# A decoder trunk on one core: turned tiles copied ahead of the exponentials, and the attention output gathered in pairs during the last parts

**Profiler page.** One profiled execution on the slowest core, in us unless ns is written; L12 is line 12 of the kernel. 1 busy time (PEld: TensorE's weight loads), 2 busy tenths in 40 slices (PEclk: granted clock), 3 DMA queues, 4 the chain that ended last, 5 costly groups with the idle time before them and its releaser, 6 DMA issues. The chain is left out here.

```text
span 2499.0 us, 51195 instructions
## 1 busy us (share of the span) xinstructions
PE 2430.0 (97%) x20548; PEld 2273.1 (91%) x20548; DVE 1568.3 (63%) x2030; ACT 1070.2 (43%) x1271; POOL 93.9 (4%) x180
## 2 busy tenths in 40 slices
PE   7999999898999999999999999999999999999996
PEld 6788862577999999999999999999999999999996
DVE  6777778566676455455456687758654554554656
ACT  3333321344465354354344445445643543543543
POOL 0000014130000000000000010000000000000000
PEclk9999999898999999999999999999999999999998
DMA  9888659786555555555544564444445455454551
GB/s 396 311 311 313 225 179 311 237 284 250 181 198 201 205 209 194 184 207 198 208 178 176 185 223 169 157 174 172 173 181 184 171 184 179 174 184 176 178 185 68
DMA packets 102829, 516.77 MB, mean 207 GB/s; under 512 B 13072, under 2 KB 29520, under 8 KB 56496
## 3 DMA queue, kind: packets, MB, share of 16 engines
q1 hardware_dynamic: 91728, 467.90, 52.2%
q0 software_dynamic: 10976, 47.11, 5.5%
HBM read 508.57 MB, written 18.95 MB: 211 GB/s over the span
## 5 line engine op out<-in xcount | busy, mean ns | idle before, releaser
L1499 DVE TENSOR_TENSOR wlo<-wraw,whi 128x2048 fp32r<-128x2048 f32 x356 | 815.3, 2290 | 596.5 <-ACT whi L1030 596.1
L1030 ACT ACTIVATE whi<-wraw 128x2048 fp32r<-128x2048 f32 x356 | 681.9, 1916 | 1038.8 <-PE psa L434 1033.0
L432 PE MATMUL psa<-xhi,whi 128*128 128x266 f32 (+1 forms) x3632 | 1047.1, 288 | 16.4 <-DVE wlo L1499 14.7
L433 PE MATMUL psa<-xlo,whi 128*128 128x266 f32 (+1 forms) x3632 | 1039.3, 286 | 0.0
L434 PE MATMUL psa<-xhi,wlo 128*128 128x266 f32 (+1 forms) x3632 | 1038.1, 286 | 0.0
L432 PEld LDWEIGHTS psa<-xhi,whi 128*128 128x128 f32 x3632 | 687.5, 189 | 49.7 <-issue 29.9
L433 PEld LDWEIGHTS psa<-xlo,whi 128*128 128x128 f32 x3632 | 688.2, 189 | 0.2
L434 PEld LDWEIGHTS psa<-xhi,wlo 128*128 128x128 f32 x3632 | 685.8, 189 | 0.0
L434 PE MATMUL psa<-hhi,wlo 128*128 128x264 f32 x2048 | 581.4, 284 | 0.0
L433 PE MATMUL psa<-hlo,whi 128*128 128x264 f32 x2048 | 581.3, 284 | 0.0
L432 PE MATMUL psa<-hhi,whi 128*128 128x264 f32 x2048 | 580.9, 284 | 0.0
(11 more groups left out here) (395 smaller groups left out, 1373.8 us busy)
## 6 DMA issues: line engine op xcount, KB each, us to landing
wraw<-in_w SPq DMA_DIRECT2D x356, 1024.0 KB, 4.8
page<-in_cmp SPq DMA_DIRECT2D x128, 384.0 KB, 4.9
kbuf<-in_selk SPq DMA_DIRECT2D x64, 192.0 KB, 3.9
kbuf<-in_selk POOLq DMA_DIRECT2D x64, 192.0 KB, 3.9
vbuf<-in_selv SPq DMA_DIRECT2D x64, 192.0 KB, 3.9
vbuf<-in_selv POOLq DMA_DIRECT2D x64, 192.0 KB, 4.0
o_win<-in_win POOLq DMA_DIRECT2D x8, 1533.0 KB, 8.3
kbuf<-in_wink SPq DMA_DIRECT2D x8, 768.0 KB, 4.6
```

The costliest lines, as they stand in the source:

```text
L432: mm(out, wh, hi[:, k, 0:w], start=(k == 0), stop=False)
L433: mm(out, wh, lo[:, k, 0:w], start=False, stop=False)
L1030: A(whi[:, p % 2, :], wraw[:, p, :], ACT.Copy).then_inc(s.hi_ready, 1)
L1499: V.tensor_tensor(wlo[:, p % 2, :], wraw[:, p, :], whi[:, p % 2, :].bitcast(F32), ALU.subtract).then_inc(s.lo_ready, 1)
```

**Starting point.**

| | us |
|---|---|
| median of three runs | 2505.98 |
| lowest, highest | 2499.68, 2505.99 |
| the profiled execution's own time | 2500.82 |
| its span | 2499.0 |
| TensorE matmul busy | 2430.0 (97%) |
| VectorE busy | 1568.3 (63%) |
| ScalarE busy | 1070.2 (43%) |

**Computes.**

```python
o = gates[:, :, 0, :, None] * o_cmp + gates[:, :, 1, :, None] * o_sel + gates[:, :, 2, :, None] * o_win
cat = jnp.concatenate([o.reshape(B, S, ATT_W), conv_out], axis=-1)
return cat @ w_out
...
def conv_module(u_ext, conv_w, conv_b, ln_g, ln_b):
    y = lax.conv_general_dilated(...) + conv_b
    return jax.nn.silu(layer_norm(y, ln_g, ln_b))
...
def masked_softmax(s, mask):
    s = jnp.where(mask, s.astype(jnp.float32), NEG)
    m = jnp.max(s, axis=-1, keepdims=True)
    p = jnp.where(mask, jnp.exp(s - m), 0.0)
    return p / jnp.maximum(jnp.sum(p, axis=-1, keepdims=True), 1e-30)
```

**Modification.**

1. ScalarE, in each step of the parts: the copies of turned tiles (exponentials, keys, queries, window weights) come ahead of the exponentials of the step, not behind them.
2. The convolution's norm: the four tiles are scaled in steps 16, 18, 19 and 20, not all in step 16; the sigmoids move from step 17 to step 20, the products with them from step 18 to steps 21 and 22.
3. The gather: TensorE turns `otok` in pairs of 128-column tiles (four transposes into one bank). Pairs 0 to 3 are turned in steps 19, 20, 21 and 24, and pairs 4 and 5 after the last part. ScalarE and VectorE split straight from PSUM, 512 columns an instruction, without the copy to `stage`. The eight sampled tokens' columns of all twelve tiles go through one bank and one instruction each. `orow` is finished in step 24 and not behind the last part. The first group of the output projection starts its first piece when four of the sixteen tiles are counted ready, and each further piece at four more.

```diff
@@ TensorE
+            def turn_pair(m, bank, done):
+                pe.wait_ge(s.otok_done, done)
+                for k in range(2):
+                    for t in range(2):
+                        c = 128 * (2 * m + k)
+                        last = nc.tensor.transpose(bank[:, 256 * k + 128 * t:256 * k + 128 * t + 128], otok[t][:, c:c + 128], ident)
+                last.then_inc(s.cat_tr, 1)
...
+                if i == 19:
+                    pe.wait_ge(s.o_half, 3)
+                    turn_pair(0, psm[:, 3, :], 1)
+                if i == 20:
+                    pe.wait_ge(s.conv_y, 5)
+                    turn_pair(1, psa[:, 0, :], 1)
+                if i == 21:
+                    pe.wait_ge(s.cat_src, 1)
+                    turn_pair(2, psm[:, 3, :], 1)
+                if i == 24:
+                    pe.wait_ge(s.cat_src, 3)
+                    turn_pair(3, psm[:, 3, :], 2)
                 if i >= 2:
                     outputs(i - 2, events[i - 2])
-            pe.wait_ge(s.o_read, 32)
             pe.wait_ge(s.o_row, 1)
-            for k in range(12):
-                if k >= 2:
-                    pe.wait_ge(s.cat_src, k - 1)
-                bank = 1 + k % 2
-                for t in range(2):
-                    nc.tensor.transpose(psm[:, bank, 128 * t:128 * t + 128], otok[t][:, 128 * k:128 * k + 128], ident)
+            pe.wait_ge(s.t_cp, flips["n"])
+            for k in range(3):
                 for c in range(0, 128, 32):
                     head, d = divmod(128 * k + c, HD)
-                    p = 32 * (head // HPG) + head % HPG
-                    last = mm(psm[c:c + 32, bank, SEQ:NT], orow[:, d:d + 32], ident[:, p:p + 29:4], start=True, stop=True)
-                last.then_inc(s.cat_tr, 1)
+                    pick = bass.AP(ident.tensor, ident.offset + head, [list(ident.ap[0]), [32, 4], [4, 8]])
+                    last = mm(psm[c:c + 32, 1, 32 * k:32 * k + 32], orow[:, d:d + 32], pick, start=True, stop=True)
+            last.then_inc(s.cat_tr, 1)
+            pe.wait_ge(s.o_read, 32)
+            turn_pair(4, psm[:, 2, :], 3)
+            turn_pair(5, psm[:, 0, :], 3)
+            pe.wait_ge(s.cat_src, 3)
...
-            group(G_EOUT, xhi, xlo, (s.x_ready, 20, 32))
+            group(G_EOUT, xhi, xlo, (s.x_ready, 16))
@@ ScalarE
+            def pair_high(m, bank, turned):
+                act.wait_ge(s.cat_tr, turned)
+                A(xhi[:, 2 * m:2 * m + 2, 0:SEQ], bank.rearrange("p (k n) -> p k n", k=2), ACT.Copy).then_inc(s.cat_hi, 1)
             for i in range(25):
+                (flip_copy of part i-1, keys_copy, queries_copy and flip_copy of ptw: moved here)
                 if i < 24:
                     (exponentials of part i)
...
-                (flip_copy of part i-1, keys_copy, queries_copy and flip_copy of ptw)
...
-                if i == 17:
+                if i in (19, 20, 21):
+                    pair_high(i - 19, psa[:, 0, :] if i == 20 else psm[:, 3, :], i - 18)
+                if i == 20:
                     for n in range(4):
                         act.wait_ge(s.conv_y, 4 + n + 1)
                         A(hg[:, n, :], stage[:, n, :], ACT.Sigmoid).then_inc(s.conv_sig, 1)
...
-            for i in range(4):
-                A(xhi[:, 12 + i, 0:NT], stage[:, i, :], ACT.Copy).then_inc(s.cat_hi, 1)
-            for i in range(12):
-                cat_high(i, i)
-                if i == 3:
-                    act.wait_ge(s.pv_mm, 32)
-                    split(G_EOUT, 0)
+            A(xhi[:, 12:16, 0:NT], stage[:], ACT.Copy).then_inc(s.cat_hi, 1)
+            act.wait_ge(s.s_mm, 24)
+            split(G_EOUT, 0)
+            pair_high(3, psm[:, 3, :], 4)
+            act.wait_ge(s.cat_tr, 5)
+            A(xhi[:, 0:12, SEQ:NT].rearrange("p (g k) n -> p k g n", k=3),
+              psm[:, 1, 0:96].rearrange("p (k g n) -> p k g n", k=3, g=4), ACT.Copy).then_inc(s.cat_hi, 1)
+            pair_high(4, psm[:, 2, :], 6)
+            pair_high(5, psm[:, 0, :], 7)
             split(G_EOUT, 1)
@@ VectorE
+            def pair_low(m, bank, high, done, n):
+                dve.wait_ge(s.cat_hi, high)
+                V.tensor_tensor(xlo[:, 2 * m:2 * m + 2, 0:SEQ], bank.rearrange("p (k n) -> p k n", k=2),
+                                xhi[:, 2 * m:2 * m + 2, 0:SEQ].bitcast(F32), ALU.subtract).then_inc(done, n)
...
+                if i == 24:
+                    (orow finished here: three products, own_rows(3))
...
-                    for n in range(4):
-                        step(V.tensor_tensor(stage[:, n, :], stage[:, n, :], rstd[:], ALU.mult))
-                        V.tensor_scalar(stage[:, n, :], stage[:, n, :], Pm("clg", n, n + 1), Pm("clb", n, n + 1), ALU.mult, ALU.add)\
-                            .then_inc(s.conv_y, 1)
-                if i == 18:
-                    for n in range(4):
+                if i in (16, 18, 19, 20):
+                    n = (16, 18, 19, 20).index(i)
+                    step(V.tensor_tensor(stage[:, n, :], stage[:, n, :], rstd[:], ALU.mult))
+                    V.tensor_scalar(stage[:, n, :], stage[:, n, :], Pm("clg", n, n + 1), Pm("clb", n, n + 1), ALU.mult, ALU.add)\
+                        .then_inc(s.conv_y, 1)
+                if i in (21, 22):
+                    for n in (2 * i - 42, 2 * i - 41):
                         dve.wait_ge(s.conv_sig, n + 1)
-                        ins = V.tensor_tensor(stage[:, n, :], stage[:, n, :], hg[:, n, :], ALU.mult)
-                    ins.then_inc(s.conv_z, 1)
+                        V.tensor_tensor(stage[:, n, :], stage[:, n, :], hg[:, n, :], ALU.mult).then_inc(s.conv_z, 1)
...
+                if i in (20, 21, 22):
+                    pair_low(i - 20, psa[:, 0, :] if i == 21 else psm[:, 3, :], i - 19, s.cat_src, 1)
-            for i in range(4):
-                cat_low(i, 12 + i)
-            for k in range(12):
-                dve.wait_ge(s.cat_tr, k + 1)
-                dve.wait_ge(s.x_ready, 16 + k + 1)
-                V.tensor_copy(stage[:, k % 4, :], psm[:, 1 + k % 2, 0:NT]).then_inc(s.cat_src, 1)
-                if k >= 1:
-                    cat_low(3 + k, k - 1)
-                if k == 5:
-                    split(G_EOUT, 0)
-            cat_low(15, 11)
+            dve.wait_ge(s.otok_done, 3)
+            split(G_EOUT, 0)
+            dve.wait_ge(s.cat_hi, 6)
+            V.tensor_tensor(xlo[:, 0:12, SEQ:NT].rearrange("p (g k) n -> p k g n", k=3), ...).then_inc(s.x_ready, 4)
+            pair_low(3, psm[:, 3, :], 5, s.x_ready, 4)
+            pair_low(4, psm[:, 2, :], 7, s.x_ready, 2)
+            pair_low(5, psm[:, 0, :], 8, s.x_ready, 2)
+            V.tensor_tensor(xlo[:, 12:16, 0:NT], stage[:], xhi[:, 12:16, 0:NT].bitcast(F32), ALU.subtract).then_inc(s.x_ready, 4)
             split(G_EOUT, 1)
```

More of the change, by code:

```diff
@@ L76 @@
 t_mm t_cp s_mm s_read s_max p_exp pv_mm o_read
-cat_src cat_hi cat_tr relu_done sq_done hh_done hid_ready
+cat_src cat_hi cat_tr otok_done relu_done sq_done hh_done hid_ready
 win_out odd_in pool_in vtr vcopied vn_done wst_done mix_mm mix_ev pool_d pool_mm sgs_tr
@@ L992, in mix_hook @@
                     pe.wait_ge(s.vn_done, 1)
-                    pe.wait_ge(s.cat_src, 16)
+                    pe.wait_ge(s.cat_src, 7)
                     for n in range(12):
@@ L1201, in _ @@
                     flip_copy(pct[:].rearrange("p a n -> p (a n)"), 128, 256)
+            def pair_high(m, bank, turned):
+                act.wait_ge(s.cat_tr, turned)
+                A(xhi[:, 2 * m:2 * m + 2, 0:SEQ], bank.rearrange("p (k n) -> p k n", k=2), ACT.Copy).then_inc(s.cat_hi, 1)
             for i in range(25):
+                if i >= 1:
+                    if i >= 3:
+                        act.wait_ge(s.pv_mm, 8 + i - 2)
+                    flip_copy(ptp[:, (i - 1) % 2, :])
+                if i % 6 == 3 and i < 18:
+                    keys_copy(i // 6 + 1)
+                if i % 6 == 4 and i < 18:
+                    g = i // 6 + 1
+                    if g == 1:
+                        act.wait_ge(s.sc_mm, 4)
+                    else:
+                        act.wait_ge(s.s_mm, 6 * (g - 1))
+                    queries_copy(g)
+                if i == 2:
+                    flip_copy(ptw[:].rearrange("p a n -> p (a n)"))
                 if i < 24:
@@ L1223, in _ @@
                             .then_inc(s.sel_exp, 1)
[L1224 to L1238, removed]
                 if i == 6:
@@ L1251, in _ @@
                         A(hg[:, n, :], stage[:, n, :], ACT.Sigmoid).then_inc(s.conv_sig, 1)
[L1254 to L1259, removed]
-            for i in range(4):
-                A(xhi[:, 12 + i, 0:NT], stage[:, i, :], ACT.Copy).then_inc(s.cat_hi, 1)
-            for i in range(12):
-                cat_high(i, i)
-                if i == 3:
-                    act.wait_ge(s.pv_mm, 32)
-                    split(G_EOUT, 0)
+            act.wait_ge(s.v_used, 40)
+            act.wait_ge(s.conv_z, 4)
```

(35 more changed lines are left out.)

**Outcome.** The edit saved 1.0% of the run time.

The changed kernel took 2478.59 us (median of four runs, 2473.41 to 2482.79) against 2505.98 us (2499.68 to 2517.82 in four runs), 27.4 us less. The ratio of the two is 0.9895, with a 95% interval of 0.9874 to 0.9917. The forecast was 2480 us. The profiled execution has a span of 2476.5 us, against 2499.0.

The account below looks back on a forecast made before the run. The prediction took nearly all of the kernel as bound by TensorE; -13 + 2.5 - 9 - 3.5 = -23 us from about 2503 us gave 2480 us, range 2470 to 2490 us.

Parts of the forecast that it names:

- The gather: Between the last write of `otok` and the first output matmul: 16.3 us falls to about 3 us, taking 13 us away.
- Turning four pairs inside the parts: In the attention parts: four pairs cost about 0.6 us of TensorE each, 2.5 us back.
- The copies first: In the parts: most of TensorE's 10.2 us wait for a copy behind exponentials goes; 9 us taken for this term.
- the clock behind the wait at step 4: After step 4's wait TensorE ran at a granted clock of 0.57; some 2 us more come with removing the wait.
- The norm: At step 17: 3.5 us wait for exponentials; 2.6 us of VectorE's norm moves away; with clock, 3.5 us gained.
- faster parts would wait for values: In the parts: DMA, at 331 GB/s with engines 1.00 busy, may take back some of the 12.5 us won.
- The sigmoids' table loads: Steps 19 to 22: with pairs' copies they hold up exponentials; time stays at 2508 us; within 0.3% 0.03, slower 0.01.

**Why the prediction was right, and what it sized wrongly.**

The forecast was 2480 us (2470 to 2490); the kernel took 2478.59. The kinds of gain and loss were right but for one loss left out, and one size was far off. The sum had 23 us; the stretch from the first scores of the parts to the first matmul of the output projection got 29.2 us shorter (163.80 to 134.64 us), 6 us more. That the time came within 1.4 us is in part luck: the medians differ by 27.4 us, 4.4 more than the sum, and the kernel before was taken at 2503 us, 3 under its median of 2505.98.

**Main cause.** The change takes away waits of TensorE, and time at half clock behind them, in two places. In the parts the copy that releases a PSUM bank no longer stands behind exponentials: with only the copies put ahead of them the stretch fell by 13.9 us and the kernel took 2488.54 us (0.9937 of before). Behind the parts the way from the last write of `otok` to the first output matmul fell from 16.3 to 2.75 us: with gather and norm changed and the copies left behind, the stretch fell by 15.0 us and the kernel took 2491.33 us (0.9944). Together that is 28.9 of 29.2 us, closer than the runs warrant, as 2.6 of the 15.0 us came ahead of any step that gather and norm touch. In the changed kernel the terms are 15.9 (copies, up to part 18) + 13.6 (gather) - 1.2 (pairs in the parts) - 2.4 (step 24) + 3.3 (the norm, as what is left) = 29.2 us.

**The gather: 13 us forecast, 13.6 measured.** The forecast said that of the 16.3 us between the last part's output and the first output matmul about 3 would stay, a weight split and a small subtraction. It is 2.75 us: split from 561.40, subtraction from 563.61, matmul at 564.12 us.

**Turning four pairs inside the parts: 2.5 us back forecast, 1.2 measured for three of them.** The steps from part 20 to 21 and from 21 to 22 last 4.52 and 4.56 us, before 4.13 and 4.16, and from part 19 to 20 it is 5.64 us, with the norm changed alone 5.25. So a pair costs 0.4 us there. The fourth is turned in step 24 and lies inside the next term.

**The row of the sampled tokens: left out, 2.4 us back.** The sum took no account of `orow` moving into step 24. VectorE works on it ahead of collecting part 22, so that the last value matmuls wait 2.47 us, and from the scores of part 23 to the last write of `otok` it is 11.19 us, before 8.79. Part of what was won behind the parts is given back in them. With VectorE collecting part 22 first and the row after it, the stretch was 134.96 us, no better than 134.64: it is VectorE's work that counts, not the order.

**The copies first: 9 us forecast, 15.9 measured up to part 18.** This is the term that was mis-sized, and the clock is where. (Over the whole stretch the copies alone gave 13.9 us, and putting only them back cost 14.2 us.) The waits came as forecast: 10.2 us for a copy fell to 0.9, with 0.9 us of new waiting for exponentials in step 5 and 0.2 us less at step 6, net 8.6 us. The other 7.3 us are matmuls that had run at half clock (1.2 GHz) behind the waits; the forecast had taken 2 us, from the clock behind the wait at step 4 alone. In the kernel before the clock of 459 to 464 us is 0.50, after TensorE had stood still for 5.9 us (columns: busy time of PE, PEld, DVE, ACT, POOL, then granted clock, DMA share, GB/s):

```profile
459.00:464.00 5.00, 4.91 (x46) 4.17 (x47) 0.33 (x1) 1.11 (x3) 0.00 (x0) 0.50 0.26 62
```

With that wait kept and TensorE given matmuls to do in it the clock stayed at 1.00 and part 6 started 4.31 us earlier, so this much of the step's cost is clock. This is what the Trainium skill, TensorE: Matmul & The Clock Gate, section "What's actually happening", says: the array runs at one of two rates, by how busy it has been recently. Here the trace agrees, with 0.50 after the wait and 1.00 without it. The other 3.0 us lie behind the waits at step 6 and step 10: the transposes and value matmuls behind the 2.15 us wait at 474.9 us, and the value matmuls behind the 3.00 us wait at 498.5 us, run at half clock in the kernel before and at full clock in the changed one. First the kernel before, then the changed one:

```profile
477.38 1.51 PE L644 MATMUL psa<-vbuf,ptw 128*32 128x96 f32 x32
...
498.54 0.64 PE L666 MATMUL psm<-const,tok 128*96 128x128 f32 x4 [3.00 <-ACT ptp L1160]
...
500.48 2.02 PE L812 MATMUL psm<-tok,ptp 128*128 128x96 f32 x8
```

```profile
471.31 0.87 PE L644 MATMUL psa<-vbuf,ptw 128*32 128x96 f32 x32
...
490.50 1.13 PE L812 MATMUL psm<-tok,ptp 128*128 128x96 f32 x8
```

How much half clock follows a wait differs between executions: with the same 5.88 us wait at step 4 it was 4.3 us in the kernel before and 1.6 us with gather and norm changed and the copies behind. So the 7.3 us are what this pair of traces shows, and not a fixed price.

**The norm: 3.5 us forecast, 3.2 measured alone.** The wait of 3.5 us for exponentials fell to 1.07 us, and another of 1.04 us came a step later. With the copies first but the norm left in one step, 2.0 of the 15.9 us went back behind this wait. With the copies first in steps 4, 10 and 16 only, and a wait as long, nothing did (13.80 us from part 18 to part 20, 13.89 before), so that the norm is worth more beside the other parts of the change is not shown.

**What might have taken it back did not come.** The forecast feared that faster parts would wait for values. DMA reached 353 GB/s with all engines busy (share 1.01, 500 to 510 us), and no wait of TensorE in the parts was ended by it. The sigmoids' table loads, named as the way to a slower kernel, take 1.28 us each in step 20, and TensorE's next transposes of exponentials (547.82 us) wait 0.2 us at most. The Trainium skill, ScalarE: Activation LUTs, section "What ACT_TABLE_LOAD costs", has about 1283 ns for the load; the trace agrees. The same sentence adds a drain, for some 2.66 us a switch; in this trace no such time shows, as the first load runs from 541.66 us, right behind the copy before it, and the first sigmoid starts at 542.96 us, so the measured 1.28 us is what a load costs here.

**What to carry to other kernels.**

Look for an engine that waits for a buffer whose release stands behind unrelated work on another engine, and put the release first; it pays in the few steps where the buffer is wanted back at once (here 3 in steps 4, 10 and 16, and one more in step 6), and elsewhere it costs nothing. Price a wait of TensorE together with the matmuls behind it that run at half clock: here 8.6 us of waits brought 7.3 us of clock with them. Give that part of the price a range, as waits of the same length were followed by 1.6 to 4.3 us of it. Where work is moved from behind a loop into it, count it in the step that it lands in, on the engine that sets that step's end.

**What the runs showed of the hardware.**

How long TensorE stays at half clock behind a wait is not set by the length of the wait. The same wait at step 4, in kernels with the same work up to there and for many steps behind, and last the kernel whose wait was filled with six matmuls that nobody needs:

| kernel | wait at step 4, us | part 4 to part 6, us |
|---|---|---|
| before | 5.88 | 19.53 |
| norm spread over four steps, alone | 5.88 | 19.34 |
| gather and norm changed, copies behind | 5.88 | 16.85 |
| before, with the wait filled | 0.72 | 15.22 |

The wait of 3.5 us for the exponentials of part 17 shows the same: from part 18 to part 20 it is 13.89 us before, 13.80 with the copies first in three steps, 15.87 with all copies first, and 16.27 with the filled wait at step 4. What sets this time the runs don't settle.

Filling the wait kept the clock up but won almost nothing by the end of that one execution. Part 6 came 4.31 us earlier, but the half clock behind the next two long waits lasted longer: from part 11 to part 12 it took 6.48 us in place of 4.32, and the output projection began only 0.4 us earlier. As such differences also come where no wait was filled, that the filled wait caused them is not shown. Windows of that kernel (busy time of PE, PEld, DVE, ACT, POOL, then granted clock, DMA share, GB/s):

```profile
460.00:466.00 6.00, 5.56 (x117) 4.39 (x117) 2.34 (x6) 2.14 (x6) 0.00 (x0) 1.00 0.47 151
...
495.00:505.00 10.00, 10.00 (x122) 7.78 (x120) 2.34 (x6) 2.28 (x6) 2.12 (x4) 0.56 0.55 184
```

The clock is 1.00 behind the filled wait, and 0.56 behind the 3.0 us wait at step 10; in the kernel before the window of 495 to 505 us, which holds the same wait, has 0.83.
